# Two depthwise-convolution blocks on TensorE through four shifted copies, the remaining blocks shared out anew, and the residual bias added behind GpSimd's sums

## The edit

Blocks 0, 2 and 4 are now VectorE's, 1 and 3 are ScalarE's with GpSimd, 5 and 7 are TensorE's, and block 6 is split with 25 taps on VectorE and 6 as products. For TensorE a block is cut into four parts of 32 channels. A part is copied four times, each copy eight tokens further on and placed on another quarter of the partitions (`u4`, 32 x 263 each, 16 copies a block). A matrix `bands` of 128 x 32 holds on its four quarters the weights of taps s, s+8, s+16 and s+24, so that eight matmuls of 32 output rows finish a part, and the four parts of a step follow each other. ScalarE makes all copies of block 5 and half of those of block 7; VectorE makes the other half, as the maximum of a part with itself (the same loop as `shifted` below, with `V.tensor_tensor(u4..., part, part, ALU.max)`). GpSimd forms `bands` in two products at the start from `eye4` and `tap_sets`, which VectorE builds with 17 small instructions. The bias goes into `h` behind GpSimd's last sum, and its load stands behind those of the first projection.

```diff
-        ON_DVE, ON_POOL, ON_PE, SHARED, SPLIT = (0, 2, 3, 5), (1, 4), 6, 7, 16
+        ON_DVE, ON_POOL, ON_PE, SHARED, SPLIT = (0, 2, 4), (1, 3), (5, 7), 6, 25
+        SHIFTS, STEPS, PART = 4, 8, P // 4
+        WIDE = S + STEPS - 1
...
             pw1_in(0)
             pw1_in(1)
-            sp.dma_start(pw2_b_row, a["a_pw2_b"].to_broadcast([P, D])).then_inc(small_in, 16)
...
             for i in range(2, KD):
                 pw1_in(i)
+            sp.dma_start(pw2_b_row, a["a_pw2_b"].to_broadcast([P, D])).then_inc(small_in, 16)
...
-            pool.wait_ge(small_in, 16)
-            pool.wait_ge(xn_ready, 2)
-            for t in range(TT):
-                nc.gpsimd.tensor_tensor(h[:, t, :], h[:, t, :], pw2_b_row, ALU.add).then_inc(hb_ready, 1)
-
             pool.wait_ge(tr_done, 4)
             nc.gpsimd.memset(mean_w, 1.0 / D).then_inc(set_by_pool, 1)
+            pool.wait_ge(dw_ready, 2)
+            for i in range(2):
+                nc.gpsimd.tensor_tensor(bands[:, i, :, :, :], eye4.unsqueeze(1).unsqueeze(1).to_broadcast([P, SHIFTS, STEPS, PART]),
+                                        tap_sets[:, i, :, :].unsqueeze(3).to_broadcast([P, SHIFTS, STEPS, PART]),
+                                        ALU.mult).then_inc(bands_ready, 1)
...
                 nc.gpsimd.tensor_tensor(acc, acc, other, ALU.add).then_inc(pool_added, 1)
 
+            pool.wait_ge(small_in, 16)
+            pool.wait_ge(xn_ready, 2)
+            for t in range(TT):
+                nc.gpsimd.tensor_tensor(h[:, t, :], h[:, t, :], pw2_b_row, ALU.add).then_inc(hb_ready, 1)
...
+            def shifted(i, parts):
+                act.wait_ge(u_ready, ON_PE[i] + 1)
+                for q in parts:
+                    for j in range(SHIFTS):
+                        ins = nc.scalar.copy(u4[i][j * PART:(j + 1) * PART, q, :], u_sb[q * PART:(q + 1) * PART, ON_PE[i], STEPS * j:STEPS * j + WIDE])
+                    ins.then_inc(u4_ready, 1)
...
-                for _ in range((0, 10, 10, 10, 10, 10, 10, CW)[m]):
+                some_products((0, 12, 9, 10, 9, 2, 0, 3)[m])
+                if m == ON_PE[0]:
+                    shifted(0, (0, 1))
+                elif m == ON_PE[0] + 1:
+                    shifted(0, (2, 3))
+                elif m == ON_PE[1]:
+                    shifted(1, (0, 1))
+                some_products((0, 0, 0, 0, 0, 6, 9, 0)[m])
...
+            conv_out(0)
+            some_products(4)
+            conv_out(1)
+            some_products(CW)
...
-            pe.wait_ge(u_ready, ON_PE + 1)
-            for w in range(CW):
-                pe.wait_ge(diag_ready, w + 1)
-                ins = nc.tensor.matmul(bank[2][:, 0:S], diag[:, w, :], u_sb[:, ON_PE, w:w + S], start=(w == 0), stop=(w == CW - 1))
-            ins.then_inc(pe_conv_done, 1)
+            for i in range(2):
+                pe.wait_ge(bands_ready, i + 1)
+                pe.wait_ge(u4_ready, SHIFTS * (i + 1))
+                pe.wait_ge(u_ready, ON_PE[i] + 1)
+                for step in range(STEPS):
+                    for q in range(SHIFTS):
+                        ins = nc.tensor.matmul(bank[4 + i][q * PART:(q + 1) * PART, 0:S], bands[:, i, q, step, :], u4[i][:, q, step:step + S],
+                                               start=(step == 0), stop=(step == STEPS - 1))
+                ins.then_inc(pe_conv_done, 1)
             pe.wait_ge(cols_ready, 2)
...
+                        if formed == ON_PE[1] + 1:
+                            shifted(1, (2, 3))
```

More of the change, by code:

```diff
@@ L204, in trunk_kernel @@
         mean_w = xn[:, 0, 0:P]
-        side = [xn[:, 1, i * S:(i + 1) * S] for i in range(4)]
-        ON_DVE, ON_POOL, ON_PE, SHARED, SPLIT = (0, 2, 3, 5), (1, 4), 6, 7, 16
+        side = [xn_flat[:, P + i * S:P + (i + 1) * S] for i in range(2)]
+        side += [spot(at_u4 + SHIFTS * WIDE + i * S, S) for i in range(2)]
+        assert at_u4 + SHIFTS * WIDE + 2 * S <= 3 * UNIT
         PRODUCTS = 10
@@ L652, in _ @@
             act.wait_ge(dw_ready, 1)
-            made, diags = iter(range(sum(CW - w0 for _, _, _, w0 in SUMS))), iter(range(CW))
+            made = iter(range(sum(CW - w0 for _, _, _, w0 in SUMS)))
             made_buffered = [0]
@@ L677, in product, with some_products @@
                     nc.scalar.activation(dst, u_sb[:, m, w:w + S], ACT.Copy, scale=dwT[:, m, w:w + 1]).then_inc(product_ready, 1)
+            def some_products(n):
+                for _ in range(n):
+                    if (p := next(made, None)) is not None:
+                        product(p)
+            def shifted(i, parts):
[4 more added lines that the diff above has]
+                    ins.then_inc(u4_ready, 1)
             for m in range(KD):
@@ L686, in _, with conv_out @@
                     nc.scalar.activation(warm[:, :], eps_c[:, :], ACT.Sqrt)
-                for _ in range((0, 10, 10, 10, 10, 10, 10, CW)[m]):
[L688 to L694, removed]
+                some_products((0, 12, 9, 10, 9, 2, 0, 3)[m])
[6 more added lines that the diff above has]
+                some_products((0, 0, 0, 0, 0, 6, 9, 0)[m])
+            def conv_out(i):
+                act.wait_ge(pe_conv_done, i + 1)
+                nc.scalar.activation(cv[:, ON_PE[i], :], bank[4 + i][:, 0:S], ACT.Identity, bias=col("dw_b", ON_PE[i])).then_inc(conv_act, 1)
+            conv_out(0)
+            some_products(4)
+            conv_out(1)
+            some_products(CW)
             for t in range(TT):
@@ L864, in _ @@
         def _(pe):
-            pe.wait_ge(const_ready, 6)
+            pe.wait_ge(const_ready, 8)
             for _ in range(6):
@@ L926, in _ @@
                             pe.wait_ge(pool_added, sums_done(ON_POOL.index(m)))
[L927 to L928 removed]
+                        elif m in ON_PE:
+                            pe.wait_ge(conv_act, ON_PE.index(m) + 1)
                         else:
@@ L1368, in _ @@
             dve.wait_ge(dw_ready, 1)
+            dve.wait_ge(set_by_pool, 1)
+            V.tensor_reduce(eye4, ident[:, :].rearrange("p (j c) -> p c j", j=SHIFTS), AX_X, ALU.add)
+            for j in range(SHIFTS):
+                n = min(STEPS, CW - STEPS * j)
+                for q in range(SHIFTS):
+                    ins = V.tensor_copy(tap_sets[j * PART:(j + 1) * PART, :, q, 0:n],
+                                        dwT[q * PART:(q + 1) * PART, ON_PE[0]:ON_PE[1] + 1:2, STEPS * j:STEPS * j + n])
+            ins.then_inc(dw_ready, 1)
             MAGIC = 1.5 * 2.0 ** 23
@@ L1395, in glu, with shifted @@
                                        in1=sg[:, m % 2, :], op0=ALU.add, op1=ALU.mult).then_inc(u_ready, 1)
+            def shifted(i, parts):
+                dve.wait_ge(u_ready, ON_PE[i] + 1)
+                for q in parts:
+                    for j in range(SHIFTS):
+                        part = u_sb[q * PART:(q + 1) * PART, ON_PE[i], STEPS * j:STEPS * j + WIDE]
+                        ins = V.tensor_tensor(u4[i][j * PART:(j + 1) * PART, q, :], part, part, ALU.max)
+                    ins.then_inc(u4_ready, 1)
             taps, last_tap, glus = 0, {}, iter(range(KD))
```

31 lines of the change are left out of this document (18 added, 13 removed).

## What the kernel has to compute

```python
def conformer_conv_module(h, norm_g, pw1_w, pw1_b, dw_w, dw_b, ln_g, ln_b, pw2_w, pw2_b):
    hn = rms_norm(h, norm_g)
    a, gate = jnp.split(hn @ pw1_w + pw1_b, 2, axis=-1)
    u = a * jax.nn.sigmoid(gate)
    u = lax.conv_general_dilated(u, dw_w[:, None, :], window_strides=(1,), padding=[(CONV_WIDTH - 1, 0)],
        dimension_numbers=('NWC', 'WIO', 'NWC'), feature_group_count=D_MODEL) + dw_b
    u = jax.nn.silu(layer_norm(u, ln_g, ln_b))
    return u @ pw2_w + pw2_b          # added to h
```

## Where the time went without the edit

| | us |
|---|---|
| three runs, median (lowest to highest) | 1106.85 (1106.59 to 1108.17) |
| the profiled execution, its own time | 1108.4 |
| its span in the trace | 1106.7 |
| TensorE busy, share of the span | 996.6, 90% |
| VectorE, ScalarE, GpSimd busy | 239.7, 176.0, 58.4 |
| read from HBM | 428.94 MB, 389 GB/s over the span |

### Its profile

One profiled execution on the slowest core, in us unless ns is written; L12 is line 12 of the kernel. 1 busy time (PEld: TensorE's weight loads), 2 busy tenths in 40 slices (PEclk: granted clock), 3 DMA queues, 4 the chain that ended last, 5 costly groups with the idle time before them and its releaser, 6 DMA issues.

```text
span 1106.7 us, 11497 instructions
## 1 busy us (share of the span) xinstructions
PE 996.6 (90%) x4840; PEld 434.0 (39%) x4840; DVE 239.7 (22%) x532; ACT 176.0 (16%) x449; POOL 58.4 (5%) x92
## 2 busy tenths in 40 slices
PE   8999999989898988889799999998998978897887
PEld 7885533233232323223255654332323232242322
DVE  6993330101020100101026624201010101020101
ACT  3876120000000000000044523000000000000000
POOL 2890000000000000000000000000000000000000
PEclk9999999999999999999999999999999999899999
DMA  9786799999999999999996659999999999999997
GB/s 313 220 352 259 296 428 429 427 427 426 430 428 426 429 428 427 428 428 428 400 381 259 248 215 358 427 428 428 426 426 431 427 427 428 428 425 431 427 422 297
DMA packets 67311, 430.73 MB, mean 389 GB/s; under 512 B 12358, under 2 KB 22685, under 8 KB 46524
## 3 DMA queue, kind: packets, MB, share of 16 engines
q1 hardware_dynamic: 67134, 429.86, 94.5%
q10 hardware_dynamic: 126, 0.14, 0.1%
HBM read 428.94 MB, written 1.05 MB: 389 GB/s over the span
## 4 chain that ended last, share of the span: by engine, by line
PE 49%; DMA 43%; SPq 4%; ACT 2%; DVE 1%; issue 1%; POOL 0%; DVEq 0%
DMA ring<-in_w_gate_up_dram 22%; PE bank L1008 15%; DMA ring<-in_w_down_dram 14%; DMA zone<-in_w_gate_up_dram 7%; PE bank L1057 6%; PE bank L903 5%; PE bank L997 4%; SPq L476 3%; PE bank L1106 3%; PE bank L1314 3%; PE bank L946 3%; PE bank L1066 2%; PE bank L1201 1%; PE bank L1223 1%; PE bank L1177 1%
## 5 line engine op out<-in xcount | busy, mean ns | idle before, releaser
L1008 PE MATMUL bank<-ring,zone 128*32 128x512 f32 x1136 | 331.9, 617 | 40.4 <-DMA ring<-in_w_gate_up_dram 29.8
L1008 PE MATMUL bank<-zone 128*32 128x512 f32 x872 | 264.1, 606 | 31.2 <-DMA zone<-in_w_gate_up_dram 15.8
L1008 PEld LDWEIGHTS bank<-ring,zone 128*32 128x32 f32 x1136 | 85.8, 113 | 218.1 <-issue 217.8
L1057 PE MATMUL bank<-ring,xT 128*32 128x512 f32 x496 | 139.9, 593 | 10.6 <-DMA ring<-in_w_down_dram 6.4
L1008 PEld LDWEIGHTS bank<-zone 128*32 128x32 f32 x872 | 67.7, 111 | 146.9 <-issue 146.9
L1545 DVE TENSOR_TENSOR xT<-xT,bank 128x512 f32<-128x512 f32 x14 | 9.6, 688 | 449.2 <-PE bank L1008 449.2
L1550 DVE TENSOR_TENSOR h<-bank,h 128x512 f32<-128x512 f32 x64 | 44.3, 691 | 255.7 <-PE bank L1106 255.5
L1057 PE MATMUL bank<-zone,xT 128*32 128x512 f32 x272 | 91.0, 593 | 4.3 <-DMA ring<-in_w_down_dram 2.0
L744 ACT ACTIVATE xT<-bank 128x512 f32<-128x512 f32 x14 | 8.4, 597 | 510.6 <-PE bank L1008 510.6
L1057 PEld LDWEIGHTS bank<-ring,xT 128*32 128x32 f32 x496 | 37.1, 110 | 80.8 <-issue 75.9
L1106 PE MATMUL bank<-zone,xT 128*128 128x512 f32 x128 | 63.4, 617 | 0.4
(11 more groups left out here) (279 smaller groups left out, 698.9 us busy)
## 6 DMA issues: line engine op xcount, KB each, us to landing
ring<-in_w_gate_up_dram SPq DMA_DIRECT2D x70, 2048.0 KB, 36.8
zone<-in_w_gate_up_dram SPq DMA_DIRECT2D x54, 2048.0 KB, 34.5
ring<-in_w_down_dram SPq DMA_DIRECT2D x38, 2048.0 KB, 36.4
zone<-in_w_down_dram SPq DMA_DIRECT2D x20, 2048.0 KB, 36.8
ring<-in_w_down_dram SPq DMA_DIRECT2D x12, 1024.0 KB, 15.5
ring<-in_a_pw_w_dram SPq DMA_DIRECT2D x8, 1024.0 KB, 12.1
ring<-in_a_pw_w_dram SPq DMA_DIRECT2D x2, 2048.0 KB, 11.2
ring<-in_w_o_dram SPq DMA_DIRECT2D x2, 2048.0 KB, 20.9
```

The source lines that it names most:

```text
L1008: ins = nc.tensor.matmul(bank[b][s * CAP:(s + 1) * CAP, :], xs[:, k, s * CAP:(s + 1) * CAP], rhs[s][:, b * HALF:(b + 1) * HALF], start=(k ...
L1057: ins = nc.tensor.matmul(bank[2 + b][s * CAP:(s + 1) * CAP, :], hidT[:, k, s * CAP:(s + 1) * CAP], units[s][:, k, b * HALF:(b + 1) * HALF] ...
```

## Forecast, written ahead of the run

Bound by loading, the convolution's end passing one for one to the kernel's end. Convolution 5.8 us later, columns 2.0 and clock 0.75 sum to 8.5 us: 1115.3 against the median; range 1107.8 to 1118.3, the forecast's own 1112.5 to 1118.3.

## Timing with the edit

New time over old: 1.0099, so slower.

| | before | after |
|---|---|---|
| median (lowest to highest) | 1106.72 (1106.35 to 1108.17) | 1118.01 (1116.72 to 1121.35) |
| ratio to before, 95% interval | | 1.0099 [1.0087, 1.0112] |
| profiled execution, its own time | 1108.4 | 1121.35 |
| its span | 1106.7 | 1119.6 |
| second projection begins at | 91.24 | 102.75 |

The change costs 11.3 us, 1.0%. The forecast was 1115.3, 8.5 us slower. The profiled execution is the slowest of the four runs of after, so steps are compared between traces and times between medians.

What follows compares the result with a forecast made beforehand.

Steps and rivals of the forecast that it cites:

- one copy's wait: VectorE's copies beside GpSimd's sums: one sum more or less to wait for, either way, in the forecast's range.
- TensorE's two blocks under 5 us each: Sign to look for in the new trace: both of TensorE's convolution blocks at under 5 us.
- TensorE's second block: After the copies: 64 matmuls in 3.8 us, at most 14 without overlap, plus 0.75 for the clock, done at 82.85.
- The bound: Whole kernel: bound by loading; the end of the convolution passes to the end of the kernel one for one.
- The copies: VectorE's eight copies each wait for GpSimd's sums, six of 0.69, adding 4.1 us; half done at 78.3, bounds 74.6 and 79.6.
- The bias: GpSimd's bias adds behind its last join: VectorE's add of the split block waits 2.3 us, bounds 0 and 4.65.
- nothing excludes anything: Rival, chance 0.25: two-input SBUF instructions of VectorE run beside GpSimd; 1.1 to 2.6 us more, 1108.3.
- only the bias waits: Rival, chance 0.2: VectorE's copies pass GpSimd's sums, the split block's add meets a bias add; 4.1 to 4.8 more, 1111.3.
- The setup or the blocks cost more: Rival, chance 0.06: GpSimd's `bands` products take twice the bias adds, or TensorE's groups don't overlap; 1119 and above.
- The clock: Half clock after TensorE's waits: 0 to 1.5 us, taken as 0.75, at its second block and again at the mean.
- The columns: Copy to `cols` behind the split block's add: 0.2 us, plus 1.8 for 32 instead of 18 mean matmuls; 2.0 us.
- The setup: VectorE's 17 small instructions and GpSimd's `bands` products at the start: 0 to 0.4 us left over, taken as 0.

Runs made afterwards that it cites:

- e2_bias: Changed kernel, with GpSimd waiting for VectorE's add of the split block before it adds the bias to h; 1115.45 us, ratio 1.0071.
- e6_before_bias: Kernel before, with the two bias adds moved from the start to behind GpSimd's last join; 1109.89 us, ratio 1.0029.
- e4_awake: Changed kernel, with matmuls without use in TensorE's waits, nine ahead of its second block and thirteen ahead of the mean; 1113.12 us, ratio 1.0055.
- e0_again: Changed kernel run once more with no edit; 1118.09 us, ratio 1.0097 to the kernel before.
- e8_best: Changed kernel with the edits of e1_cols, e2_bias, e3_onein, e5_prod, nine unused matmuls ahead of TensorE's second block, split block at 27 taps; 1105.22 us, ratio 0.9983.
- e1_cols: Changed kernel, with the copy to `cols` again behind the third of VectorE's own blocks, ahead of the split one; 1116.20 us, ratio 1.0081.
- e9_bands: Kernel of e8_best, with GpSimd making `bands` only after the first gated block; 1105.93 us, ratio 0.9986 to the kernel before.
- e10_before_late: Kernel before, with the two bias adds behind VectorE's add of the split block, which GpSimd waits for; 1106.86 us, ratio 0.9998.
- e5_prod: Changed kernel, with ScalarE making the last four products ahead of the eviction of TensorE's second block; 1111.74 us, ratio 1.0045.
- e3_onein: Changed kernel, with VectorE's eight copies as a one-input COPY instead of a two-input maximum; 1116.59 us, ratio 1.0081.

## Review

### Why the prediction was right, and where its sum was off

The direction and the order of the chain's steps held, and the number fell into the range. That last was partly luck: 1118.01 is 0.3 us below the upper end of 1118.3, and by the terms given for it (one copy's wait of 0.69 more, the clock at 3.0 instead of 1.5) that end comes to 8.5 + 0.69 + 1.5 on 1106.85, which is 1117.5; the range was written 0.8 wider than its terms. One of the signs to look for failed: TensorE's two blocks under 5 us each. The first took 3.67, the second 6.50. By its own steps, against the first trace of after:

| step | forecast | measured |
|---|---|---|
| last gated block done | 71.4 | 71.8 |
| ScalarE's half of the copies done | 74.6, at most 76 | 76.7 |
| VectorE's half done | 78.3 | 77.7 |
| TensorE's second block | 3.8 + 0.75 | 6.50 |
| eviction to the end of the join | 4.5 | 4.5 |
| end of the join to the end of the add | 2.75 | 2.6 |
| columns, and the mean with the clock | 0.2 + 4.1 + 0.75 | 0.15 + 6.5 |
| second projection later by | 8.5 | 11.5 |

*The bound.* It holds in every kernel that was run: a begin between 87.7 and 102.8, and 1015 or 1017 us behind it.

*The copies.* The end was nearly right by two errors that cancel. A copy takes 0.43, not 0.34 (eight are 0.7 us longer); a sum beside it adds 0.43, not its whole 0.69 (six are 1.5 us shorter). ScalarE's copies I set by two copies 0.26 apart out of `bank`; out of SBUF they take 0.42, a product's time, and the upper end was passed by 0.7. It mattered little, since VectorE's half was later.

*The bias.* 2.03 us more for the add (2.47 for 0.44), forecast 2.3. e2_bias and e6_before_bias show it by itself in either kernel. Of the rivals, "nothing excludes anything" fell with this and with the copies' 0.86, and "only the bias waits" fell with the copies. "The setup or the blocks cost more" fell too: GpSimd's two products for `bands` took 3.78 us, less than the bias adds' 4.65, and TensorE's first block 3.67 for the 3.8 of the forecast.

*The clock: the term that was mis-sized.* I took the one stretch at half clock that I had read, with its loss of 1.5 us, and half of it, 0.75, for each of the two waits, 1.5 at most. e4_awake gives the real size: 2.8 us for the block (6.50 and 3.67) and 2.7 for the mean (6.51 and 3.84). The lower clock lay on nearly all of the block and most of the mean. With 4.0 us more than the forecast's 1.5, less about 0.6 for the copies and some tenths elsewhere, 8.5 becomes 11.5. The row was of work that lay behind a 2.73 us wait; here the waits were 5.03 and 7.35 us, which followed from the sum; the upper bound should have been a whole piece at half clock, 3.8 and 4.1 us more.

*A third stretch.* In the trace of after, as in e0_again and e8_best, twenty instructions ahead of the experts also ran at the lower clock, 1.6 us more. The forecast had none there, and the traces of the other kernels don't show it. The spans of the two first traces differ by 12.9 and the medians by 11.3; how often this stretch occurs in the runs behind the medians isn't known.

*The columns.* The 14 instructions that ran ahead before came behind the add, as forecast; e1_cols gives back 1.15 us by the begin and 1.9 by the median, of the 2.0.

*The setup.* Its cost was taken at nothing, and between the two first traces that held: the first gate stood at 21.37 against 21.52, in both behind a sigmoid that came late by TensorE's slow start. No trace has the kernel before, as it is, without that start. In e0_again, without the slow start, the sigmoid was done by 19.1 and the gate stood at 20.29, as VectorE's two instructions waited for GpSimd's products; in the kernel before they waited for the bias adds in the same place. e9_bands and e10_before_late bring the gate to 19.4, and neither median moves by what can be told from e8_best and from before.

### What to carry to other kernels

Price an instruction of VectorE that reads and writes SBUF alone, with one input or two, by what GpSimd runs beside it. Here 0.29 became 0.71, 0.43 became 0.86 and 0.44 became 2.47. So look at what stands in GpSimd's queue at that moment before a copy or an add is given to VectorE, and choose the step behind which a long GpSimd instruction is put.

A wait of TensorE can be paid twice, as a wait and as half clock on the piece behind it; take the whole piece at half clock as the upper bound, and fill the wait with matmuls without use or with early parts of the next step. Both pieces here came down to 3.67 and 3.84 us when the waits were filled.

When an engine serves two others in turn, let it first do the work that another engine is waiting for, and only then the step for which it has to wait itself: four products behind an eviction cost 6 us here.

### What the runs showed of the hardware that was not expected

- The exclusion of VectorE and GpSimd slows both: the copies by 0.43 us each, GpSimd's sums from 0.73 to 0.91 beside two-input copies and to 0.77 beside one-input copies. A 128x1024 add of GpSimd holds VectorE's add for 2.0 of its 2.3 us.
- A one-input copy of 32x263 on VectorE takes 0.29 us alone, the maximum of the part with itself 0.43; with a sum of GpSimd beside each, 0.71 and 0.86.
- Two waits of TensorE of 5.0 and 7.4 us cost 5.5 us of half clock besides, and waits of 2.1 us 1.65 (e6_before_bias) and 1.6 (e5_prod, the mean in 5.47 for 3.84). In e4_awake waits of 1.81 and 1.57 us cost nothing. The length of the wait doesn't settle the cost: behind 7.35 us the mean took 6.50 in after and 5.85 in e3_onein.
- Single executions of one kernel differ by more than 5 us (1115.7 to 1121.0 in e0_again). Two stretches of TensorE differ between traces: twenty instructions ahead of the experts, 2.5 or 4.1 us, and the first three microseconds of the first projection, slow in the first trace of after and not in e0_again, at a granted clock that reads 1.00 in both. That these make up the scatter isn't shown.
